# A decoder layer on eight cores: first projection in two K phases, attention scores of two units in four banks, one addition on another engine

## The diff under test

Three things are changed. In the first group's `zv`, the pieces of both weight blocks come interleaved, both halves of the columns are computed for the first four K steps of all blocks of a half group and then for the next half group, and the last four K steps follow; VectorE adds bias and first sum, and later the second sum, into float32 in two regions that are used later (`reg2`, `reg4`). The row of the bias is loaded first and spread by TensorE between two runs of 12 matmuls on zeros; the matmuls on zeros between the pieces are gone. In the attention, at every second unit the scores of two units are computed in one go, into banks 0 to 3 instead of 0 and 1; transposes have bank 4 instead of 2 and 3, values bank 5 instead of 4, and dense products 6 and 7 instead of 5 to 7. In the last layer norm, the second half of one addition goes from VectorE to GpSimd.

```diff
--- before.py
+++ after.py
@@ -538,9 +538,9 @@
         B_zero = Buf("zero")
         P.op("dve", lambda e: e.memset(zero[:, 0:640], 0.0), writes=[B_zero])
         stage = [(reg1[:, i * 1024:(i + 1) * 1024], Buf("stage%d" % i)) for i in range(2)]
+        ld(rowz, bzv_d[0:1, :], B_h[0:2])
         ld(stage[0][0], xt_d[0, 0], [stage[0][1]])
         ld(stage[1][0], wz_d[0, 0], [stage[1][1]])
-        ld(rowz, bzv_d[0:1, :], B_h[0:2])
         ld(bcol[:], bcol_d[:, :], [C["bcol"]])
         xflat = {th: xp[th].rearrange("p k t -> p (k t)") for th in range(2)}
         B_r00 = Buf("r0_0b")
@@ -551,13 +551,14 @@
         cp(xflat[0][:, 0:1024], stage[0][0], [stage[0][1]], [B_x[0][0]])
         act(ring[0][:, 0:512], stage[1][0][:, 0:512], AF.Copy, [stage[1][1]], [B_ring[0][0]])
         cp(ring[0][:, 512:1024], stage[1][0][:, 512:1024], [stage[1][1]], [B_r00])
+        first(ring[1], wz_d[1], 0, B_ring[1])
         for kp in range(1, 4):
             first(xflat[0], xt_d[0], kp, B_x[0])
-            first(ring[0], wz_d[0], kp, B_ring[0])
-        for kp in range(4):
-            first(ring[1], wz_d[1], kp, B_ring[1])
-        for kp in range(4):
-            first(xflat[1], xt_d[1], kp, B_x[1])
+            for half in range(2):
+                first(ring[half], wz_d[half], kp, B_ring[half])
+            if kp % 2 == 1:
+                for k1 in (kp - 1, kp):
+                    first(xflat[1], xt_d[1], k1, B_x[1])
 
         def keep_busy(n, after):
             def f(e):
@@ -569,13 +570,15 @@
             o.deps.update(after)
             return o
 
-        def spread_bias(after):
+        def spread_bias():
             def f(e):
                 e.matmul(ps[:, 6, :], lhsT=ones1, rhs=rowz[:, 0:512], start=True, stop=True)
                 return e.matmul(ps[:, 7, :], lhsT=ones1, rhs=rowz[:, 512:1024], start=True, stop=True)
-            timed(P.op("pe", f, reads=B_h[0:3], writes=[B_ps[6], B_ps[7]]), 1.8).deps.add(after)
+            timed(P.op("pe", f, reads=B_h[0:3], writes=[B_ps[6], B_ps[7]]), 1.1)
             cp(bzv, flat2(6), [B_ps[6], B_ps[7]], [B_bzv])
-        keep_busy(24, [])
+        keep_busy(12, [])
+        spread_bias()
+        keep_busy(12, [])
         ring_pump()
         load_x(0, "h")
 
@@ -707,57 +710,57 @@
                 t = lst[:, s, :]
                 ts(vln[:, blk, :], zt, t[:, 12:13], ALU.subtract, bzt + [B_st[s], B_rs[s]], [B_vln[blk]], t[:, 15:16], ALU.mult)
 
-            def zv_part(th, half, kps):
-
-                for kp in kps:
-                    def fz(e, kp=kp):
+            zf = [r_[:].rearrange("p h e t -> p (h e t)").bitcast(F32).rearrange("p (b n) -> p b n", b=4) for r_ in (reg2, reg4)]
+            B_z = [[[Buf("z") for _ in range(2)] for _ in range(4)] for _ in range(2)]
+
+            def zv_part(th, half, kp):
+
+                out = []
+                for b4 in range(4):
+                    def fz(e, b4=b4):
                         r = None
                         for k in (2 * kp, 2 * kp + 1):
-                            for b4 in range(4):
-                                r = e.matmul(ps[:, 4 * half + b4, :], lhsT=xp[th][:, k, b4 * 128:b4 * 128 + 128], rhs=wz[half][:, k, :],
-                                             start=(k == 0), stop=(k == 7))
+                            r = e.matmul(ps[:, 4 * half + b4, :], lhsT=xp[th][:, k, b4 * 128:b4 * 128 + 128], rhs=wz[half][:, k, :],
+                                         start=(k % 4 == 0), stop=(k % 4 == 3))
                         return r
-                    o = timed(P.op("pe", fz, reads=[B_x[th][kp], B_ring[half][kp]] + ([B_r00] if half == kp == 0 else []),
-                                   writes=B_ps[4 * half:4 * half + 4]), 1.73)
-                return o
-
-            def zv_take(th, half):
+                    out.append(timed(P.op("pe", fz, reads=[B_x[th][kp], B_ring[half][kp]] + ([B_r00] if half == kp == 0 else []),
+                                          writes=[B_ps[4 * half + b4]]), 0.432))
+                return out
+
+            def zv_sum(th, half, second):
+
+                hs = slice(half * 512, half * 512 + 512)
                 for b4 in range(4):
-                    if half == 0:
-                        zc[th * 4 + b4] = h2(4 + 2 * b4)
-                    zt, bzt = zc[th * 4 + b4]
-                    hs = slice(half * 512, half * 512 + 512)
-                    tt(zt[:, hs], ps[:, 4 * half + b4, :], bzv[:, hs], ALU.add, [B_ps[4 * half + b4], B_bzv], [bzt[half]])
-                    if half == 1:
-                        act(zt, zt, AF.Gelu_apprx_tanh, bzt, bzt)
+                    zt, bzt = zf[th][:, b4, :], B_z[th][b4]
+                    if second:
+                        tt(zt[:, hs], ps[:, 4 * half + b4, :], zt[:, hs], ALU.add, [B_ps[4 * half + b4], bzt[half]], [bzt[half]])
+                        if half == 1:
+                            act(zt, zt, AF.Gelu_apprx_tanh, bzt, bzt)
+                    else:
+                        zc[th * 4 + b4] = (zt, bzt)
+                        tt(zt[:, hs], ps[:, 4 * half + b4, :], bzv[:, hs], ALU.add, [B_ps[4 * half + b4], B_bzv], [bzt[half]])
+
+            def zv_phase(th, kps):
+                for kp in kps:
+                    for half in range(2):
+                        last = zv_part(th, half, kp)
+                        if kp % 2 == 1:
+                            zv_sum(th, half, kp == 3)
+                return last
 
             if g == 0:
-                for kp in range(4):
-                    last = zv_part(0, 0, range(kp, kp + 1))
-                    if kp == 1:
-                        spread_bias(last)
-                    elif kp < 3:
-                        keep_busy(4, [last])
-                zv_take(0, 0)
-                load_consts([zv_part(0, 1, range(1))])
-                zv_part(0, 1, range(1, 4))
-                zv_take(0, 1)
+                zv_phase(0, (0, 1))
+                zv_phase(1, (0, 1))
+                load_consts(zv_phase(0, (2,)))
+                zv_phase(0, (3,))
+                load_more_consts(zv_phase(1, (2,)))
+                zv_B(0)
+                zv_B(1)
+                zv_phase(1, (3,))
                 for b4 in range(4):
-                    zv_B(b4)
-                    if b4 >= 1:
-                        zv_C(b4 - 1)
-                zv_C(3)
-                load_more_consts([zv_part(1, 0, range(1))])
-                zv_part(1, 1, range(1))
-                for kp in (1, 2):
-                    zv_part(1, 0, range(kp, kp + 1))
-                    zv_part(1, 1, range(kp, kp + 1))
-                zv_part(1, 0, range(3, 4))
-                zv_take(1, 0)
-                zv_part(1, 1, range(3, 4))
-                zv_take(1, 1)
-                rest = [lambda: zv_B(4), lambda: [zv_B(5), zv_C(4), prepare_consts()], lambda: [zv_B(6), zv_C(5), spatial_bias()],
-                        lambda: [zv_B(7), zv_C(6)], lambda: zv_C(7)]
+                    Prog.alias_after(B_sg, B_z[0][b4])
+                rest = [lambda: [zv_B(2), zv_C(0)], lambda: [zv_B(3), zv_C(1), prepare_consts()], lambda: [zv_B(4), zv_C(2)],
+                        lambda: [zv_B(5), zv_C(3), spatial_bias()], lambda: [zv_B(6), zv_C(4)], lambda: [zv_B(7), zv_C(5)], lambda: [zv_C(6), zv_C(7)]]
             else:
                 pipeline(NB, [zv_A, zv_B, zv_C], [0, 1, 2])
                 rest = []
@@ -875,6 +878,9 @@
             if prev is None:
                 Prog.alias_after(B_ablk, [B_zero])
                 Prog.alias_after(B_at, [B_cst, B_tri, B_idf, C["ones"]])
+                for b4 in range(4):
+                    for th in range(2):
+                        Prog.alias_after([b_[th] for b_ in B_q], B_z[1][b4])
             else:
                 for th in range(2):
                     Prog.alias_after([B_at[th]], prev["h"][0][th])
@@ -939,7 +945,7 @@
                 dense.append([q_] if i < 7 else [q_, rel((g, "q", 0)), rel((g, "q", 1))])
                 dense.append(gbs.pop(0))
             dense += gbs
-            set_banks([5, 6, 7])
+            set_banks([6, 7])
 
             units = [(th, hk, b) for th in range(2) for hk in range(4) for b in range(4)]
             NU = len(units)
@@ -948,17 +954,20 @@
             def att_S(t):
                 th, hk, bb = units[t]
                 blk = th * 4 + bb
-
-                def f(e):
-                    r = None
-                    for sub in range(2):
-                        for p_ in range(2):
-                            base = p_ * 64
-                            r = e.matmul(ps[:, p_, sub * 192:(sub + 1) * 192],
-                                         lhsT=qT[base:base + 64, th, hk, 2 * bb + sub].rearrange("p c q -> p (c q)"),
-                                         rhs=kdT[base:base + 64, hk, blk * 128 + sub * 64:blk * 128 + sub * 64 + 192], start=True, stop=True)
-                    return r
```

(35 more changed lines are left out.)

## What the kernel has to compute

```python
h = x @ W_in + b_in                     # split into q, k, v, z, gate_a, gate_g
y_a = sliding_window_attention(q, k, v, sinks) @ W_branch_attn
                                        # 16 query heads, 4 key/value heads of 64, window 128
u, v = split(gelu(z)); y_g = (u * (tril(W_s) @ LN(v) + b_s)) @ W_branch_gmlp   # per 128 positions
mix = sigmoid(gate_a) * y_a + sigmoid(gate_g) * y_g
x = LN(alpha * x + mix @ W_out)
x = LN(alpha * x + relu(x @ W_up)**2 @ W_down)     # D = 1024, D_FF = 4096
```

## Baseline

| | |
|---|---|
| time, median of 3 runs | 1023.45 us (1023.17 to 1023.72) |
| profiled execution: its own time / span of its slowest core | 1023.09 / 1021.6 us |
| busy share of the span: TensorE, its weight loads, VectorE, ScalarE, GpSimd | 99, 48, 57, 34, 10% |
| chain that ended last: TensorE, DMA, GpSimd | 95, 3, 1% |
| VectorE's busy share in the first attention stage (102 to 204 us, four slices) | 0.7, 0.8, 0.8, 0.8 |
| VectorE's reading of a gated product (L418, 128x512 from PSUM), mean of 128 | 691 ns |
| granted TensorE clock over the span, as a share of full speed | 0.998 |

### Profiler output for the unedited kernel

One profiled execution on the slowest core, in us unless ns is written; L12 is line 12 of the kernel. 1 busy time (PEld: TensorE's weight loads), 2 busy tenths in 40 slices (PEclk: granted clock), 3 DMA queues, 4 the chain that ended last, 5 costly groups with the idle time before them and its releaser, 6 DMA issues.

```text
span 1021.6 us, 17073 instructions; the slowest of 8 cores (1020.1 to 1021.6 us)
## 1 busy us (share of the span) xinstructions
PE 1008.6 (99%) x5918; PEld 495.3 (48%) x5918; DVE 586.6 (57%) x1255; ACT 344.3 (34%) x539; POOL 101.9 (10%) x160
## 2 busy tenths in 40 slices
PE   8999999999999999999999999999999999999996
PEld 3456555554444444444444645555444444444443
DVE  3866788846785312344576738886496842134354
ACT  0356554531324200331124655444132430023221
POOL 4210000000110000001123000000010100010013
PEclk9999999999999999999999999999999999999999
DMA  9996143253687902953198322543266564087022
GB/s 158 190 174 114 32 76 62 43 145 74 132 145 150 156 5 41 164 84 84 82 172 148 66 42 43 88 69 72 85 144 125 84 126 80 1 125 123 1 83 83
DMA packets 20630, 98.85 MB, mean 97 GB/s; under 512 B 2369, under 2 KB 3265, under 8 KB 12098
## 3 DMA queue, kind: packets, MB, share of 16 engines
q0 software_dynamic: 13200, 73.14, 43.8%
q1 hardware_dynamic: 7346, 24.61, 7.0%
HBM read 162.50 MB, written 8.39 MB: 167 GB/s over the span
## 4 chain that ended last, share of the span: by engine, by line
PE 95%; DMA 3%; POOL 1%; DVE 0%; issue 0%; DVEq 0%; POOLq 0%
PE ps L457 64%; PE ps L1228 21%; DMA ring<-wst 3%; PE ps L999 2%; PE ps L957 2%; PE ps L857 1%; PE ps L1020 1%; PE ps L1021 1%; PE ps L1145 1%; PE ps L1051 1%; PE ps L785 1%; PE ps L1241 1%; POOL xT_s L549 0%; POOL ring L549 0%; DVE scr L418 0%
## 5 line engine op out<-in xcount | busy, mean ns | idle before, releaser
L457 PE MATMUL ps<-reg,ring 128*128 128x512 bf16 x1536 | 344.9, 379 | 0.0
L457 PE MATMUL ps<-xT_s,ring 128*128 128x512 bf16 x1104 | 251.2, 377 | 0.4 <-DMA ring<-wst 0.4
L457 PEld LDWEIGHTS ps<-reg,ring 128*128 128x128 bf16 x1536 | 147.4, 98 | 175.7 <-issue 4.4
L1228 PE MATMUL ps<-ring,reg 128*128 128x512 bf16 x992 | 214.8, 379 | 0.0
L429 ACT ACTIVATE scr<-ps 128x512 f32<-128x512 f32 x128 | 76.5, 598 | 259.2 <-PE ps L457 254.7
L457 PEld LDWEIGHTS ps<-xT_s,ring 128*128 128x128 bf16 x1104 | 102.6, 98 | 116.8 <-issue 6.3
L1228 PEld LDWEIGHTS ps<-ring,reg 128*128 128x128 bf16 x992 | 97.1, 98 | 117.0
L418 DVE SCALAR_TENSOR_TENSOR reg<-ps,scr 128x512 bf16<-128x512 f32 x128 | 88.5, 691 | 111.2 <-ACT scr L429 111.0
L429 ACT ACTIVATE scr<-scr,amx 128x384 bf16<-128x384 f32 x128 | 71.6, 609 | 64.3 <-DVE amx L418 56.2
L969 DVE CUSTOM_DVE_ANT_1 scr<-ps,lnbuf 128x384 f32<-128x384 f32 x128 | 69.3, 546 | 29.6 <-PE ps L957 29.0
L485 POOL DMA_DIRECT2D ring<-wst x62 | 34.6, 562 | 424.7 <-PE ps L457 169.6
(11 more groups left out here) (103 smaller groups left out, 812.5 us busy)
## 6 DMA issues: line engine op xcount, KB each, us to landing
ring<-wst POOLq DMA_DIRECT2D x62, 1024.0 KB, 10.8
regK<-x SPq DMA_DIRECT2D x16, 512.0 KB, 6.3
y<-scr SPq DMA_DIRECT2D x15, 512.0 KB, 2.6
lnbuf<-lnrep SPq DMA_DIRECT2D x4, 1024.0 KB, 9.8
xT_s<-xt POOLq DMA_DIRECT2D x2, 1024.0 KB, 21.5
ring<-wz POOLq DMA_DIRECT2D x2, 1024.0 KB, 10.5
xT_s<-xt POOLq DMA_DIRECT2D x7, 256.0 KB, 20.0
ring<-wz POOLq DMA_DIRECT2D x7, 256.0 KB, 15.6
```

Source lines behind the costliest of these rows:

```text
L457: r = e.matmul(out, lhsT=a, rhs=b, start=(k == 0), stop=(k == 7))
L1228: r = e.matmul(ps[:, b2 + half, :], lhsT=hreg[fi // 8][:, th, fi % 8, bb * 128:(bb + 1) * 128], rhs=wd[quarter][:, fi % 4, half * 512:(hal ...
```

## Measured

New time over old: 0.9917, so faster.

| | before | after |
|---|---|---|
| median of 5 runs | 1023.45 us | 1014.92 us |
| span of the slowest core | 1021.6 us | 1013.3 us |

The ratio is 0.9917 (95% interval 0.9905 to 0.9929): 8.5 us less, beyond the lower bound of the range forecast. These are the page's lines of the kernel after: span, busy shares, the shares of the chain, and the reading of a gated product on VectorE.

A forecast was written before the change was run, and what follows sets the result against it. The prediction took TensorE to bound the kernel nearly everywhere. It summed 1023.45 - 6.1 (paired scores) + 1.3 (bank waits) - 0.4 (first projection) + 0.2 (end) = 1018.4 us, range 1015.5 to 1021.6.

The forecast's parts named there:

- Now and then TensorE will wait. I give that 1.3 us: Attention: with fewer dense and transpose banks, TensorE sometimes waits for a reader on busy VectorE; 1.3 us more.
- the strongest way to slower: Attention stages: with two banks, some 90 dense products each wait 0.1 us, 9 us against 6.1, ending at 1026; slower 0.13.
- 32 x 0.19 = 6.1 us: Attention: eight scores at once cost 0.55 instead of 0.74 us; over 32 pairs 6.1 us less, all on the path.
- That load has the same bytes ahead of it: After the first projection: next matmuls wait for a weight load landing at 42.26 us, with unchanged bytes ahead of it.
- the 0.4 us for the first projection: First projection: can finish a few us earlier on TensorE, but the next weight load limits the gain; 0.4 us less.
- 0.2 us more at the end: Last layer norm: the moved addition puts GpSimd's second half beside the last block's root; 0.2 us more.
- a forecast of 4.8, 0.4 and -0.2: Predicted savings: attention 4.8 us (-6.1 + 1.3 in time), first projection 0.4 us, end -0.2 us, meaning 0.2 more.

## Looking back

### Why the prediction was wrong

The direction and the main mechanism were right, and the size was not: 1018.4 us was forecast, with 1015.5 as the lowest, and 1014.92 was measured.

**The main cause is that the scores of two units are sent together.** With the attention's part alone the kernel took 1015.96 us against 1022.80, and its two attention stages were 6.77 us shorter in the trace. With the same banks, but one unit's scores at a time, it took 1023.11 us, and the stages were as long as before (485.85 against 485.86 us). A single unit cost 0.37 us, of which only two steps of 0.08 are streaming: eight scores cost 0.53, four steps of 0.08 and the same rest of 0.21. The rows agree: 0.13 us in front of scores and 0.03 between value matmuls. No run separates this drain from the weight loads at the same change of rows.

**"Now and then TensorE will wait. I give that 1.3 us": this step failed.** The dense products have two banks instead of three and the transposes one instead of two, and I took a small loss for it from VectorE's busy share. There is none: the kernel with only the banks rearranged shows no wait of TensorE in either attention stage and took 1.0003 of the time before, and the attention's part with the pairs shows none either. A busy share of 0.8 says little of how late one operation comes. Between two uses of a bank lie a dense product of 1.73 us and the pieces around it, and the reader needs 0.69 us, so it fits. The same kernel disposes of the strongest way to slower, 0.1 us of wait for each of some 90 dense products.

**"32 x 0.19 = 6.1 us" was too small by a tenth.** The step between pairs of matmuls came from rounded rows (0.34 less 0.248). It is 0.08 us, so a pair saves 0.21 us and 32 pairs 6.7, and the stages gave back 6.77 us with the attention's part alone and 6.98 us in the whole change.

**"That load has the same bytes ahead of it": wrong, and the 0.4 us for the first projection came near by luck.** The first streamed weights landed 29.5 us after their issue instead of 33.0, at 38.8 instead of 42.3 us. The loads of constants had been issued at 23.1 us and come at 31.4 now, behind a later matmul, so less may have stood in the way; no run moved them alone. In this row of the issues of 9.2 to 9.9 us the least value belongs to these weights, before and then after:

```profile
DMA to landing us min/median/max: 33.0/36.2/39.4
```

```profile
DMA to landing us min/median/max: 29.5/32.5/35.5
```

TensorE could not use it, since it ended this projection only at 41.3 us. The bias matmuls now run before the first products, a cast of weights waited behind the copy of the bias, and then nine products ran at half the clock. The clock fell there on 16 of the 32 cores in the four profiles with the new projection, and on none of the 32 with the old one. The cores with the fall start their first scores at 103.7 to 104.8 us (mean 104.35), the others with the new projection at 102.7 to 103.9 (103.53), and those with the old one at 103.5 to 106.1 (104.43). By these means the new order gave about 0.9 us where the clock stayed up and 0.1 where it fell, and the slowest core, which sets the time, was one with the fall in all four profiles. The 0.52 us between the slowest cores of before and after is no more than what the slowest cores of the old projection differ by (104.5 to 106.1 us). Alone the new projection took 1022.54 against 1022.80 us, with an interval that holds no effect; no run kept the clock up on every core.

**"0.2 us more at the end": wrong, and so was my next theory, 0.6 to 0.8 us less.** The moved addition is worth nothing: alone it took 1.0002 of the time before, with ends of 17.14 to 17.21 us over the cores against 17.14 to 17.23 (the end runs from the first weight load of the last product to the end of the span), and the whole change took 1014.80 us without it and 1014.93 with it. It frees VectorE of 0.6 us, but the end hangs on GpSimd: on the start of the last block's root (the power of one column that its layer norm needs), its length, and 6.73 us of DRAIN (its closing wait) behind it; in all eight profiles the span ends 0.2 us after that. GpSimd's second half of the addition ends 0.6 us before that root starts (1002.74 + 2.49 = 1005.23, the root at 1005.83), so it delays nothing. That row could have been worked out from the trace before: there the first half ends at 1011.39 and the root starts at 1013.70.

**The end gave 0.8 us that the sum did not have.** The moved addition is not the cause: the end is 16.45 us without it, and 16.8 us with the attention's part alone or the first projection alone, which leave the tail as it was. Against the kernel before, the scalar operation ahead of the root comes 0.39 instead of 0.77 us behind the aggregate, and the root takes 0.55 instead of 0.92 us. It takes 0.55 in the three profiles where it starts ahead of VectorE's first operation with two inputs from SBUF, and 0.92 in the five where it starts behind it. The Trainium skill, in "SBUF — State Buffer", SBUF: two separate sides, gives VectorE operations with two SBUF inputs and GpSimd one shared port pair, held by whoever starts first; the order agrees with it, the length only in part, since the 0.37 us more are less than the 0.51 us that VectorE's operation still had to run in the kernel before. Why VectorE pauses at one place in one program and at another in the next is open: the profile calls it issue, and no run was made for it.

Together: 6.98 us from the attention, 0.52 from the start (two single executions), 0.81 from the end, against a forecast of 4.8, 0.4 and -0.2. Of the 2.2 us missed in the attention, 1.3 are the wait that did not come and the rest is the pair that saved more.

### What to carry to other kernels

Count what a short group of matmuls costs beside its streaming: when it needs another row tiling than its neighbours, gather several such groups into one, even at the price of banks that only give slack. Judge the loss of a buffer by the time between two uses against the time of its reader, not by the reader's busy share. At the end of a program, look at every engine's closing wait before shortening the last visible chain: here GpSimd's last instruction set the end 6.7 us later, and work taken from VectorE, with the stores done earlier for it, was worth nothing.

### What the runs showed of the hardware

In the first projection after, the granted clock of TensorE fell on four of the eight cores, the slowest among them; before, it fell on none. The timeline of the weight loads on the slowest core after:

```profile
13.98 0.15 PEld L723 LDWEIGHTS ps<-ring,xT_s 128*128 128x128 bf16 x1 [0.28 <-issue]
14.41 0.15 PEld L723 LDWEIGHTS ps<-ring,xT_s 128*128 128x128 bf16 x1 [0.28 <-issue]
```

The granted clock by stretches (us of the stretch, busy time of the engines with counts, granted clock, DMA share, GB/s), for the slowest core after, core 0 of the same execution, and the slowest core before:

```profile
12.00:17.00 5.00, 4.49 (x14) 1.55 (x13) 1.36 (x3) 0.00 (x0) 0.00 (x0) 0.66 0.99 150
```

```profile
12.00:17.00 5.00, 4.49 (x20) 1.80 (x20) 1.64 (x3) 0.00 (x0) 0.00 (x0) 1.00 1.05 162
```

```profile
12.00:17.00 5.00, 4.62 (x17) 1.68 (x16) 0.38 (x1) 0.00 (x0) 0.00 (x0) 1.00 1.11 159
```

On the slowest core the products stand 0.43 us apart, the lower level of 1.2 GHz, from 13.1 to 16.9 us, against 0.22 at 2.4 GHz: nine of them lose 1.9 us. Before the fall TensorE had run the two bias matmuls on one row in float32 (9.64 to 11.5 us), four products, and had waited 0.5 us. Core 0 ran the same sequence 0.75 us later, with the bias matmuls from 10.39 us, and stayed at 2.4 GHz. In the kernel before, the same two bias matmuls stand between products and the clock stays at 2.4 GHz. So neither the bias matmuls nor this sequence decide it alone; what does was not tried.
